# An encoder block on 8 cores: the second norm's squares on GpSimd, the first norm's multiplies on VectorE

## The diff under test

GpSimd gets the squares of the second norm (`pool_s2`, which takes over the steps that ScalarE's `act_s2` had) and loses the multiplies of the first norm (`pool_m1`). VectorE now does per tile a `scalar_tensor_tensor` (times gain, times the reciprocal root) and a `tensor_tensor` (plus x) where it did one `scalar_tensor_tensor` (times gain, plus x). The semaphores follow.

```diff
-        def pool_m1(e):
+        def pool_s2(e):
             for b in range(NCH):
+                n = chunk_n(b)
                 for m in range(8):
-                    yield by(due("1", b, 0) + 1 + m, "2", b, 0)
-                    n = chunk_n(b)
+                    yield by(due("1", b, 0) + 4 + m, "2", b, 0) + 1
+                    e.wait_ge(v_x1, 8 * b + m + 1)
                     if m == 0:
-                        e.wait_ge(a_nr, stat_at("1", b, 0))
-                    e.tensor_tensor(mix[:, m, 0:n], mix[:, m, 0:n], rs[0][:, 0:n], op=ALU.mult).then_inc(l_m1, 1)
+                        e.wait_ge(p_d, p_at("1", b, 0))
+                    e.tensor_tensor(sq[:, m, 0:n], mix[:, m, 0:n], mix[:, m, 0:n], op=ALU.mult).then_inc(l_s2, 1)
...
-            parts = [Feed(f(e)) for f in (pool_conv_w, pool_casts, pool_z, pool_ysq, pool_or, pool_s1, pool_m1, pool_s3, pool_gu, pool_m3)]
+            parts = [Feed(f(e)) for f in (pool_conv_w, pool_casts, pool_z, pool_ysq, pool_or, pool_s1, pool_s2, pool_s3, pool_gu, pool_m3)]
...
                         elif kind == "2":
-                            e.wait_ge(a_s2, 8 * b + m + 1)
+                            e.wait_ge(l_s2, 8 * b + m + 1)
...
                 if kind == "1" and b > 0:
-                    e.wait_ge(l_m1, 8 * b)
+                    e.wait_ge(v_m1, 8 * b)
...
-        def act_s2(e):
-            for b in range(NCH):
-                n = chunk_n(b)
-                for m in range(8):
-                    yield by(due("1", b, 0) + 4 + m, "2", b, 0) + 1
-                    e.wait_ge(v_x1, 8 * b + m + 1)
-                    if m == 0:
-                        e.wait_ge(p_d, p_at("1", b, 0))
-                    e.activation(sq[:, m, 0:n], mix[:, m, 0:n], AF.Square).then_inc(a_s2, 1)
...
-            parts = [Feed(f(e)) for f in (act_h, act_s2, act_norm, act_t, act_mg, act_raw)]
+            parts = [Feed(f(e)) for f in (act_h, act_norm, act_t, act_mg, act_raw)]
...
                     yield by(due("1", b, 0) + 3 + m, "2", b, 0)
                     u = x_use(b, m)
-                    e.wait_ge(l_m1, 8 * b + m + 1)
+                    if m == 0:
+                        e.wait_ge(a_nr, stat_at("1", b, 0))
+                    e.scalar_tensor_tensor(mix[:, m, 0:n], mix[:, m, 0:n], pcol(P_GPOST + m), rs[0][:, 0:n],
+                                           op0=ALU.mult, op1=ALU.mult).then_inc(v_m1, 1)
+                    e.wait_ge(v_m1, 8 * b + m + 1)
                     e.wait_ge(d_xr[u % NXR], 16 * (u // NXR + 1))
-                    e.scalar_tensor_tensor(mix[:, m, 0:n], mix[:, m, 0:n], pcol(P_GPOST + m), xr[u % NXR][:, 0:n],
-                                           op0=ALU.mult, op1=ALU.add).then_inc(v_x1, 1)
+                    e.tensor_tensor(mix[:, m, 0:n], mix[:, m, 0:n], xr[u % NXR][:, 0:n], op=ALU.add).then_inc(v_x1, 1)
```

More of the change, by code:

```diff
@@ L458, in build_program @@
         d_yw, d_x1, d_out, d_ya = S("d_yw"), S("d_x1"), S("d_out"), S("d_ya")
-        l_s1, a_s2, l_s3, l_m1, l_m3 = (S(x) for x in ("l_s1", "a_s2", "l_s3", "l_m1", "l_m3"))
+        l_s1, l_s2, l_s3, v_m1, l_m3 = (S(x) for x in ("l_s1", "l_s2", "l_s3", "v_m1", "l_m3"))
         a_raw, a_mg, v_mu, v_t0, v_t2, a_t, v_gt, l_gu, v_x1, v_h2c, v_h2, v_y = (S(x) for x in (
```

## The program it belongs to

```python
def rms_norm(x, g, eps=1e-6):
    y = x * lax.rsqrt(jnp.mean(x * x, axis=-1, keepdims=True) + eps)
    return y * g

h = rms_norm(x, g_mix_pre)
u = h @ w_mix_in                                   # 3072 columns
mix = concat([conv_mixer(u[..., :1536]),           # gated conv, group norm
              diff_attention(u[..., 1536:])]) @ w_mix_out   # 4 heads, all 4096 keys
x = x + rms_norm(mix, g_mix_post)                  # "first norm" below
h = rms_norm(x, g_ffn_pre)                         # "second norm" below
f = conv_glu_ffn(h, w_ffn_up, conv_w, conv_b, w_ffn_down)   # d_ff 2816
x = x + rms_norm(f, g_ffn_post)                    # third norm
```

## The kernel as it stood

| | before |
|---|---|
| median of 3 runs | 2854.66 us |
| profiled execution, its own time | 2857.26 us |
| its span on the slowest core (core 4) | 2855.6 us |
| spans of the 8 cores | 2841.3 to 2855.6 us |
| mean granted TensorE clock of the cores | 0.970 to 0.978 |
| TensorE busy | 2488.5 us, 87% |
| VectorE busy | 1898.4 us, 66% |
| ScalarE busy | 1875.8 us, 66% |
| GpSimd busy | 827.9 us, 29% |

### One profiled run, no edit

One profiled execution on the slowest core, in us unless ns is written; L12 is line 12 of the kernel. 1 busy time (PEld: TensorE's weight loads), 2 busy tenths in 40 slices (PEclk: granted clock), 3 DMA queues, 4 the chain that ended last, 5 costly groups with the idle time before them and its releaser, 6 DMA issues.

```text
span 2855.6 us, 64204 instructions; the slowest of 8 cores (2841.3 to 2855.6 us)
## 1 busy us (share of the span) xinstructions
PE 2488.5 (87%) x19582; PEld 1588.6 (56%) x19582; DVE 1898.4 (66%) x3374; ACT 1875.8 (66%) x2792; POOL 827.9 (29%) x822
## 2 busy tenths in 40 slices
PE   5997889988898899898988988998988998988865
PEld 2443555555565565565655655665655665665544
DVE  3553555557658758758757767767757768758675
ACT  3433555667767778768767768768867868767432
POOL 1333333321223133133133133133133133133332
PEclk9998999999999999999999999999999999999989
DMA  6324443453344344345344344354344354354464
GB/s 155 103 75 76 90 84 76 88 143 102 92 138 140 96 145 135 97 141 141 97 141 138 90 151 136 94 156 134 99 152 130 93 158 134 99 156 144 127 204 138
DMA packets 212310, 348.97 MB, mean 122 GB/s; under 512 B 39792, under 2 KB 105328, under 8 KB 210928
## 3 DMA queue, kind: packets, MB, share of 16 engines
q1 hardware_dynamic: 208816, 319.17, 38.2%
q0 software_dynamic: 3168, 25.69, 5.5%
HBM read 324.33 MB, written 61.34 MB: 135 GB/s over the span
## 4 chain that ended last, share of the span: by engine, by line
PE 46%; DVE 26%; issue 14%; ACT 5%; DMA 4%; POOL 1%; DVEq 1%; SPq 0%; ACTq 0%; POOLq 0%
PE PS L856 9%; PE PS L844 9%; PE PS L913 8%; PE PS L925 6%; PE PS L887 4%; DVE g L1301 4%; DVE u L1301 3%; DVE at L1338 3%; PE PS L900 3%; DVE u L1299 2%; PE PS L799 2%; ACT pT L1095 2%; PE PS L801 2%; DVE fb L1378 2%; PE PS L795 2%
## 5 line engine op out<-in xcount | busy, mean ns | idle before, releaser
L1095 ACT ACTIVATE pT<-PS,tab 128x768 bf16<-128x768 f32 (+1 forms) x1280 | 1105.4, 878 | 244.6 <-PE PS L844 145.1
L913 PE MATMUL PS<-h,w 128*128 128x386 bf16 (+1 forms) x3872 | 770.2, 327 | 60.2 <-DVE fb L1281 22.5
L844 PE MATMUL PS<-qz,kT 128*128 128x384 bf16 (+1 forms) x2816 | 685.1, 325 | 147.0 <-ACT pT L1095 99.0
L856 PE MATMUL PS<-vt,pT 128*128 128x129 bf16 x8192 | 686.0, 222 | 22.4 <-DVE acc L1198 10.3
L856 PEld LDWEIGHTS PS<-vt,pT 128*128 128x128 bf16 x8192 | 576.9, 99 | 211.2 <-issue 44.1
L913 PEld LDWEIGHTS PS<-h,w 128*128 128x128 bf16 x3872 | 379.9, 99 | 318.0 <-issue 95.8
L737 POOL TENSOR_TENSOR u<-g,u 128x384 f32<-128x384 f32 (+1 forms) x242 | 262.0, 1083 | 775.4 <-DVE u L1303 775.4
L925 PE MATMUL PS<-at,wd 128*128 128x384 bf16 (+1 forms) x1936 | 389.4, 328 | 35.9 <-ACT rg L1025 17.0
L844 PEld LDWEIGHTS PS<-qz,kT 128*128 128x128 bf16 x2816 | 217.7, 99 | 203.3 <-issue 188.6
L1301 DVE SCALAR_TENSOR_TENSOR g<-rg,par,g 128x384 f32<-128x384 f32 (+1 forms) x242 | 177.6, 734 | 209.2 <-ACT g L1036 208.7
L925 PEld LDWEIGHTS PS<-at,wd 128*128 128x128 bf16 x1936 | 190.0, 99 | 165.0 <-issue 59.6
(11 more groups left out here) (110 smaller groups left out, 2739.7 us busy)
## 6 DMA issues: line engine op xcount, KB each, us to landing
w<-wup_s SPq DMA_DIRECT2D x484, 256.0 KB, 2.8
wd<-wdn_s SPq DMA_DIRECT2D x176, 352.0 KB, 3.5
w<-wout_s SPq DMA_DIRECT2D x88, 256.0 KB, 3.1
xr<-xT SPq DMA_DIRECT2D x80, 192.0 KB, 3.5
x_s<-mix SPq DMA_DIRECT2D x40, 384.0 KB, 4.6
xt<-xT SPq DMA_DIRECT2D x7, 2048.0 KB, 11.7
xr<-x_s SPq DMA_DIRECT2D x72, 192.0 KB, 3.3
yT<-fb SPq DMA_DIRECT2D x36, 384.0 KB, 4.5
```

Source lines behind the costliest of these rows:

```text
L844: ins = e.matmul(ps[2 * (DN.pos[g] % 2) + m][:, 0:n], kT[h][:, kb * 128:(kb + 1) * 128], qz[f % 4][:, m, 0:n], start=True, stop=True)
L856: ins = e.matmul(ps[4 + m][:, 129 * s:129 * (s + 1)], pT[g % NPT][:, m, s * 128:(s + 1) * 128], vt[:, kb, h, 0:129], start=(ST.first[g] an ...
L913: ins = e.matmul(o[:, 0:nn], w8[r8 % NW8][:, k, :], h2[:, k, 0:nn], start=(k == 0), stop=(k == 7))
L1095: e.activation(pT[g % NPT][:, :, 0:n], sc_pair(g, n), AF.Exp, bias=tcol(col), scale=0.125).then_inc(a_ex, 1)
```

## A guess before measuring

TensorE was taken as the limit on the whole, VectorE next. Per block, 2 us lost to later sums and evacuations against 1.5 us gained made +0.5 us x 11, about 6 us: predicted 2860 us, range 2838 to 2885.

## Measured

Slower: a run takes 1.3% more time than it did.

The kernel with the change is slower: the ratio to the kernel before is 1.013, 95% interval 1.011 to 1.015, which on 2855.55 us is about 37 us (31 to 43). The profiled one is the latter; its span on the slowest core, core 4 as before, is 2890.9 us.

What follows compares the result with a forecast made beforehand.

Steps and rivals of the forecast that it cites:

- Which engine limits: Stage of 34 us in each block: TensorE limits on the whole (28.5 us busy), VectorE comes next (25.2 us).
- VectorE's added work, 8 x 0.62 = 4.9 us per block: First norm's tiles: a second VectorE pass, priced by the first at 0.62 us, adds about 53 us in all.
- GpSimd is given eight squares: nothing, as it has room: Each block: GpSimd loses eight multiplies of 1.00 us, gains eight squares of 0.83 us, at no cost.
- ScalarE's relief, 1.5 us per block gained: Second norm's squares leave ScalarE: half of TensorE's 2.9 us wait for exponentials goes, 1.5 us per block gained.
- I put that at 2 us per block: Sums land some 4 us later, the second norm's statistics product waits, down projections' evacuations slip: 2 us per block lost.
- The way to the other side: VectorE's extra 4.9 us fit its 8.8 idle us; 1.5 us x 11 off, 2838 us; faster by over 0.2%: 0.33.

## Afterwards

### Why the prediction missed by its size

The main cause of the measured 37 us (ratio 1.013) is VectorE's time in the stretch between the first and the second norm, where its queue is nearly full and holds the evacuations that TensorE's next down projection needs. TensorE's waits for these evacuations grew from 9.3 to 46.4 us over the span. In a block looked at closely the stretch grew from 36.7 to 40.7 us and VectorE's work in it from 26.6 to 31.1 us. Adding one unused VectorE pass per tile to the kernel before, in the same steps, cost 34 us; the same passes 8 steps before the first norm's sum, where VectorE was busy 2.2 of 14.2 us, cost 5 us with the same total of VectorE work. That VectorE's time in this place costs is shown by these two runs. That it goes by way of the evacuations is shown by the waits of the changed kernel; in the run with the unused passes, where ScalarE kept the squares, most of it went by way of late exponentials, for which TensorE waited about 19 us more.

- **Which engine limits: right.** The prediction said that VectorE comes next after TensorE there and that evacuations of down projections would slip. TensorE's waits for those two evacuations ahead of the next down projection rose from 1.4 to 6.9 us in that block. It also said that the second norm's statistics product would wait behind the later sums: its waits for squares came to 5.1 us over the span, against 2.5 before, a small part.
- **VectorE's added work, 8 x 0.62 = 4.9 us per block: about right as busy time, in part by luck, and short as queue time.** It measured 4.5 us more busy, 47.8 us in the whole kernel against the 53 us forecast. The luck is in the next point. Beside that VectorE stood 0.17 us between each multiply and the add that needs it, 14.7 us in the whole kernel, and this sum had no such term. With the multiplies moved alone the kernel was 25 us slower (1.0087), of which VectorE's busy time explains 22.7 us and the gaps another 14.5 us of queue, more than was lost. How much of the loss the gaps make by themselves was not tried.
- **"GpSimd is given eight squares: nothing, as it has room": wrong, two missing terms that cancelled.** With the squares moved alone, the kernel was 21 us slower (1.0074) though VectorE's program was the same: VectorE was 30 us more busy. With an unused GpSimd pass per tile at that place and the squares left on ScalarE it was 28 us slower (1.0098). GpSimd had room, but VectorE's passes beside its own took longer. The multiplies that GpSimd gave up had done the same to VectorE: with them moved alone, 88 added passes of 0.56 us, about 48 us, made VectorE only 22.7 us more busy. With the squares moved as well it was 25.1 us more busy again. So about 25 us went and 25 us came, and the forecast of VectorE's work came out near although it had neither. The 21 and the 25 us of the halves do not add up to the 37; why they do not was not tried.
- **ScalarE's relief, 1.5 us per block gained: seen as a shorter wait; what it is worth in time stays open.** TensorE's wait for exponentials in the stretch fell from 2.9 to 1.4 us, and by 11.6 us over the span, about 1.1 us per block. Right after the multiplies begin, the exponentials come up to 2.2 us earlier. TensorE may then only reach sooner a bank that VectorE has yet to empty; no run relieved ScalarE without loading GpSimd, so how much of the relief is kept is not shown.
- **The step that failed: "I put that at 2 us per block".** This was the prediction's term for what the later sums and evacuations cost TensorE, two fifths of VectorE's added work. Over the ten blocks that run beside attention, the down projection's waits for an emptied bank alone grew by 37.1 us, 3.7 us per block, and TensorE's waits for VectorE's passes on attention's results grew by another 12.5 us. The term was set by holding VectorE's 30.1 us against TensorE's 28.5, though neither fills the stage of 34 us; what decided was the order in VectorE's queue. Net, after ScalarE's relief, 3.6 us per block showed on average (4.0 in the block looked at) against 0.5 predicted, hence about 37 us and not 6, and times of 2891 and 2893 us, 6 and 8 us above the range's upper end.
- **The way to the other side, VectorE's extra work fitting into its 8.8 idle us: wrong.** In the stage before, most of that idle time was in two pieces, 2.15 us ahead of the first residual sum and 4.65 us after the last. In both VectorE waits for a product of TensorE, with its instructions in a fixed order, so work placed between them could hardly use it: with the change the second piece only shrank to 3.30 us.

The Trainium skill's page "GPSIMD Engine Reference", section "Specifications", says that GpSimd shares its SBUF interfaces with VectorE, with contention for VectorE instructions that have two SBUF inputs or run in a 2-port mode. The trace agrees: the residual sum, with two SBUF tensors, went from a mean of 813 to 964 ns when GpSimd also squared, and the copy out of PSUM stayed at 555 and 554 ns.

### What to carry to other kernels

Read an engine's room where its instructions will stand in the queue, not from its share of the span: the same 88 passes cost 34 us, about 39 us (17 to 60) or 5 us by place alone, with VectorE at 68% of the span each time. An elementwise pass moved to GpSimd is also paid by VectorE if it is working on SBUF tensors at that moment, so look at what VectorE does there before calling GpSimd free. Splitting one fused pass into two that depend on each other costs the second pass and the gap between them, and everything queued behind waits for both (0.56 and 0.17 us per tile here).

### What the runs showed of the hardware

- A GpSimd pass with two float32 inputs beside a VectorE pass with two SBUF inputs stretches the VectorE pass: the three 128x128 passes of `oy` took 0.86 us with GpSimd idle and 2.57 us while GpSimd ran four squares. In the kernel before, no residual sum without a GpSimd pass beside it took more than 0.62 us, and the longest with one took 1.44 us. GpSimd's own squares grew little: their median was 0.83 us in the kernel after, and 0.87 us with the squares moved alone.
- A VectorE copy or add that reads PSUM was not stretched: 555 and 554 ns, 551 and 550 ns, before and with the squares moved alone.
- Between a VectorE pass and the next one that needs its result lay 0.17 us of idle time, 85 times in the kernel after; an independent next pass started up to 0.1 us before the recorded end of the one in front (add from 1482.29 for 0.56 us, next start 1482.77).
